# Moving the extra expert blocks of a mixture layer from the end into the middle of the expert steps

### What does this kernel compute?

```python
def hier_moe(xn, w_rg, b_rg, w_re, b_re, w_gate, w_up, w_down):
    xf = xn.reshape(-1, D_MODEL)
    lg = (xf @ w_rg) + b_rg
    p_grp = jax.nn.softmax(lg, axis=-1)
    g_star = jnp.argmax(lg, axis=-1)                       # 1 of 4 groups
    le = ((xf @ w_re) + b_re).reshape(-1, N_GROUPS, EXP_PER_GROUP)
    le_g = jnp.take_along_axis(le, g_star[:, None, None], axis=1)[:, 0]
    top_v, top_i = lax.top_k(le_g, TOP_K_IN_GROUP)         # 2 of 8 experts of the group
    w_tok = jax.nn.softmax(top_v, axis=-1) * jnp.take_along_axis(p_grp, g_star[:, None], axis=1)
    eid = g_star[:, None] * EXP_PER_GROUP + top_i
    comb = jnp.sum(jax.nn.one_hot(eid, N_EXPERTS) * w_tok[..., None], axis=1)
    hid = jax.nn.silu(jnp.einsum('nd,edf->nef', xf, w_gate)) * jnp.einsum('nd,edf->nef', xf, w_up)
    y = jnp.einsum('nef,efd->nd', hid * comb[..., None], w_down)
```

### What does the change do?

The places of the late experts are filled from the front: experts with one extra block stand in places 11, 12, 13 and so on, where they stood at the end before. The two steps of extra blocks are run as the 8th and the 10th of 18, where they were the 17th and 18th (and in the reverse order). Extra block n has the home of place 11 + n. The queue needs the owners of the first four extra blocks before its first late load, so these are computed ahead of the steps; the owners of the others only where more than four exist. The loads are issued in the order in which their homes come free. The two diagonal tiles used at the end are written after the first two steps' rows instead of ahead of them.

```diff
--- before.py
+++ after.py
@@ -129,7 +129,8 @@
 NBLK = NE + N_OVER
 NPAIR = NBLK // 2
 NUSUAL = NE // 2 + 2
-STEPS = list(range(NE // 2)) + list(range(NUSUAL - 1, NE // 2 - 1, -1))
+AHEAD = 11
+STEPS = list(range(7)) + [16, 7, 17] + list(range(8, 16))
 MAX_OVER = 2 * T // BR
 NOWHERE = 65536.0
 
@@ -357,7 +358,6 @@
         ROUTING = 6 * D
         xeT = [cut(ROUTING + 1024 * s, KD, P, base=mg_flat) for s in range(2)]
         cv_flat = cv[:, :, :].rearrange("p a b -> p (a b)")
-        AHEAD = 11
         EARLY, KEPT_ROOM, BESIDE = [ROUTING, ROUTING + 2 * D, mg_flat], [ROUTING + 2 * D, 2 * KD * T, mg_flat], [NT * (BR + 3 * NBLK), CC * T, cv_flat]
 
         def room(*shape, where=EARLY):
@@ -403,7 +403,7 @@
         so_far = room((NT + 1) * NE // 2).bitcast(BF16)
         e_no, n_over_words, shift, place64 = (room(NE, where=KEPT_ROOM) for n in range(4))
         n_over = n_over_words.bitcast(I32)
-        g_no, one_e, over_at, kept, may_keep, from_end, other_shift, moved, shift_less = (room(NE) for n in range(9))
+        g_no, one_e, over_at, kept, may_keep, late64, must_move, other_shift, moved = (room(NE) for n in range(9))
 
         def blocks_of(p):
             return STEPS[p] if p < NUSUAL else p
@@ -416,13 +416,15 @@
         assert HOMES_W == AHEAD
         KEPT = 2 * NUSUAL - NE
 
+        ALL_OWNERS = 3 + 2 * 6
+
         def block_of(x):
             return 2 * blocks_of(x // 2) + x % 2
 
         def home_w(x):
 
             over = block_of(x) - NE
-            return (NE - 1 - over if 0 <= over < KEPT and x < 2 * NUSUAL else x) % HOMES_W
+            return (block_of(x) if over < 0 else AHEAD + over if x < 2 * NUSUAL else x) % HOMES_W
 
         def in_home(x):
             return [y for y in range(x) if home_w(y) == home_w(x)]
@@ -787,9 +789,9 @@
             asked = {}
 
             def next_gate_up(x):
-                asked[x] = used, e = placed(x) if x < NE else over(x)
+                asked[x] = used, e = over(x) if block_of(x) >= NE else placed(block_of(x))
                 freed(x, 1)
-                if x < NE:
+                if used is None:
                     gate_up(x, e)
                     return
                 sp.nop(nofuse=True)
@@ -810,17 +812,14 @@
                 with sp.Else():
                     sp.sem_inc(s_wd[home_w(x)], 16)
 
-            sp.wait_ge(s_eid, 1)
-            for x in range(HOMES_W, 2 * NUSUAL):
-                if x == NE:
-                    sp.wait_ge(s_eid, 3)
-                next_gate_up(x)
-                if x - 2 >= HOMES_W:
-                    next_down(x - 2)
-            next_down(2 * NUSUAL - 2)
-            next_down(2 * NUSUAL - 1)
+            sp.wait_ge(s_eid, 3)
+            asks = [(in_home(x)[-1], x, next_gate_up) for x in range(2 * NUSUAL) if in_home(x)]
+            asks += [(in_home(x)[-1] + 2, x, next_down) for x in range(2 * NUSUAL) if in_home(x)]
+            for _, x, ask in sorted(asks, key=lambda one: one[:2]):
+                ask(x)
             more = more_blocks(sp)
             with sp.If(more < NE):
+                sp.wait_ge(s_eid, ALL_OWNERS)
                 for x in range(2 * NUSUAL, 2 * NPAIR):
                     _, e = over(x)
                     freed(x, 1)
@@ -1776,7 +1775,7 @@
             merged_out(0)
             scaled(0)
             first, second = firsts_seconds[:, 0, :], firsts_seconds[:, 1, :]
-            for t, x in ((lg[:, :, 0:NG], 0.0), (lg[:, :, NG:8], NEG), (best, 0.0), (best_g, 0.0), (firsts_seconds, 0.0), (so_far[:, 0:NE], 0.0), (may_keep[:, 0:HOMES_W], 0.0), (may_keep[:, HOMES_W:], float(BR)), (one_e, 1.0), (ones_b, 1.0)):
+            for t, x in ((lg[:, :, 0:NG], 0.0), (lg[:, :, NG:8], NEG), (best, 0.0), (best_g, 0.0), (firsts_seconds, 0.0), (so_far[:, 0:NE], 0.0), (may_keep[:, 0:HOMES_W], 0.0), (may_keep[:, HOMES_W:], 1.0), (must_move[:, 0:HOMES_W], float(BR)), (must_move[:, HOMES_W:], 0.0), (one_e, 1.0), (ones_b, 1.0)):
                 V.memset(t, x)
             V.memset(kept_run, 0.0)
             st.do(V.memset(run, 0.0))
@@ -1787,7 +1786,7 @@
             for g in range(NG):
                 V.memset(g_no[:, g * EPG:(g + 1) * EPG], float(g))
             V.tensor_scalar(over_at, e_row, -1.0, float(BR * (NE - 1)), ALU.mult, ALU.add)
-            V.tensor_scalar(from_end, e_no, -1.0, float(NE - 1), ALU.mult, ALU.add)
+            V.tensor_scalar(late64, may_keep, float(BR), None, ALU.mult)
             V.tensor_copy(block_id[:, 0:NE], e_no)
             V.tensor_scalar(block_id[:, NE:NBLK], blocks, float(NE), None, ALU.add)
             for n in range(2):
@@ -1824,17 +1823,18 @@
             at, total = slot(J_POS)[:, 0:NT * NE], slot(J_POS)[:, 512:512 + NE]
             st.do(V.tensor_scalar(n_over, total, -1.0, 0.0, ALU.add, ALU.max))
             st.do(V.tensor_scalar(n_over, n_over, 6, None, ALU.arith_shift_right))
-            st.mark(V.tensor_tensor_scan(run[:, 1:], one_e, n_over, 0.0, ALU.mult, ALU.add))
-            st.do(V.scalar_tensor_tensor(kept, n_over, 1.0, may_keep, ALU.is_equal, ALU.mult))
+            st.mark(V.scalar_tensor_tensor(kept, n_over, 1.0, may_keep, ALU.is_equal, ALU.mult))
+            st.do(V.tensor_tensor_scan(run[:, 1:], one_e, n_over, 0.0, ALU.mult, ALU.add))
             st.mark(V.tensor_tensor_scan(kept_run[:, 1:], one_e, kept, 0.0, ALU.mult, ALU.add))
-            st.mark(V.scalar_tensor_tensor(other_shift, run[:, 0:NE], float(BR), over_at, ALU.mult, ALU.add))
-            st.do(V.tensor_tensor(moved, kept, from_end, ALU.mult))
-            st.mark(V.tensor_scalar(other_shift, other_shift, kept_run[:, NE:NE + 1], None, ALU.add))
-            st.do(V.tensor_tensor(moved, moved, kept_run[:, 0:NE], ALU.subtract))
-            st.mark(V.scalar_tensor_tensor(shift_less, kept_run[:, 0:NE], 2.0, other_shift, ALU.mult, ALU.subtract))
-            st.do(V.tensor_tensor(place64, moved, e_row, ALU.add))
-            st.do(V.scalar_tensor_tensor(shift_less, kept, 1.0 / BR, shift_less, ALU.mult, ALU.mult))
-            st.mark(V.tensor_tensor(shift, other_shift, shift_less, ALU.add))
+            st.do(V.scalar_tensor_tensor(other_shift, run[:, 0:NE], float(BR), over_at, ALU.mult, ALU.add))
+            st.mark(V.scalar_tensor_tensor(place64, kept_run[:, 0:NE], -float(BR), e_row, ALU.mult, ALU.add))
+            st.do(V.scalar_tensor_tensor(other_shift, must_move, kept_run[:, NE:NE + 1], other_shift, ALU.mult, ALU.add))
+            st.mark(V.scalar_tensor_tensor(place64, late64, kept_run[:, NE:NE + 1], place64, ALU.mult, ALU.add))
+            st.do(V.scalar_tensor_tensor(shift, other_shift, -float(BR * (NE - 1 - AHEAD)), kept, ALU.add, ALU.mult))
+            st.mark(V.scalar_tensor_tensor(moved, kept_run[:, 0:NE], float(BR), place64, ALU.mult, ALU.subtract))
+            st.do(V.tensor_tensor(shift, other_shift, shift, ALU.subtract))
+            st.do(V.scalar_tensor_tensor(moved, moved, float(BR * AHEAD), kept, ALU.add, ALU.mult))
+            st.do(V.tensor_tensor(place64, place64, moved, ALU.add))
             st.do(V.tensor_tensor(by_tile(at_place), by_tile(at), place64.unsqueeze(1).to_broadcast([P, NT, NE]), ALU.add))
             give(V.scalar_tensor_tensor(by_tile(jump), by_tile(at), float(BR), shift.unsqueeze(1).to_broadcast([P, NT, NE]), ALU.is_ge, ALU.mult), J_POS)
             result_of(dve, J_POS)
@@ -1868,25 +1868,27 @@
             st.do(V.tensor_reduce(moved[:, 0:late], expert_at, AX.X, ALU.add))
             V.tensor_copy(eid[:, 2 * N_OVER + HOMES_W:], moved[:, 0:late]).then_inc(s_eid, 1)
 
-            def owners_of_blocks():
-
-                by_block = lambda x: x.unsqueeze(1).to_broadcast([P, N_OVER // 2, NE])
-                st.do(V.tensor_tensor(shift, shift, place64, ALU.add))
-                st.mark(V.tensor_scalar(missing, blocks, run[:, NE:NE + 1], float(NE), ALU.is_ge, ALU.mult))
-                st.mark(V.tensor_scalar(resident[:, 0:KEPT], blocks[:, 0:KEPT], float(BR), kept_run[:, NE:NE + 1], ALU.mult, ALU.is_lt))
-                st.do(V.tensor_scalar(shift, shift, 1.0 / BR, -float(NE - 1), ALU.mult, ALU.add))
-                st.do(V.tensor_tensor(place64, shift, n_over, ALU.add))
-                for half in range(2):
-                    n = slice(half * N_OVER // 2, (half + 1) * N_OVER // 2)
-                    number = blocks[:, n].unsqueeze(2).to_broadcast([P, N_OVER // 2, NE])
-                    st.mark(V.tensor_tensor(owner, by_block(shift), number, ALU.is_le))
-                    st.do(V.tensor_tensor(ended, by_block(place64), number, ALU.is_le))
-                    st.do(V.tensor_tensor(owner, owner, ended, ALU.subtract))
-                    st.do(V.tensor_tensor(owner, owner, by_block(e_no), ALU.mult))
-                    st.do(V.tensor_reduce(owners[:, n], owner, AX.X, ALU.add))
-                st.do(V.scalar_tensor_tensor(missing[:, 0:KEPT], resident[:, 0:KEPT], float(NE), missing[:, 0:KEPT], ALU.mult, ALU.add))
-                V.tensor_copy(eid[:, 0:N_OVER], missing).then_inc(s_eid, 1)
```

(37 more changed lines are left out.)

### Where does the old version spend its time?

How to read it: one execution, slowest core, us unless ns; L and a number is a source line. 1 busy time by engine, 2 the same in 40 slices (tenths; PEclk the granted TensorE clock), 3 DMA queues, 4 the chain that set the end, 5 groups by cost and what they waited for, 6 DMA issues and landing times.

```text
span 821.4 us, 11732 instructions
## 1 busy us (share of the span) xinstructions
PE 770.2 (94%) x4540; PEld 540.2 (66%) x4540; DVE 377.6 (46%) x813; ACT 198.4 (24%) x432; POOL 168.7 (21%) x268
## 2 busy tenths in 40 slices
PE   5999999999899989999999999999999898997865
PEld 3657778878666667777767777774457855564431
DVE  2201999894488869103026532322236634221116
ACT  3000112131466651215226530000010112221213
POOL 2348548030000015000025220011000212321010
PEclk9999999999999999999999999999998999999886
DMA  9786545178000016522135359408008689998547
GB/s 311 169 30 190 156 104 150 47 224 271 1 1 2 1 37 172 180 77 52 51 92 166 105 159 324 197 1 294 26 33 307 248 287 411 406 401 340 176 146 246
DMA packets 90338, 135.32 MB, mean 165 GB/s; under 512 B 29477, under 2 KB 64449, under 8 KB 89119
## 3 DMA queue, kind: packets, MB, share of 16 engines
q1 hardware_dynamic: 74559, 97.74, 35.8%
q0 software_dynamic: 11104, 32.71, 13.8%
q10 hardware_dynamic: 4616, 4.08, 1.6%
HBM read 127.80 MB, written 20.61 MB: 181 GB/s over the span
## 4 chain that ended last, share of the span: by engine, by line
PE 83%; DVE 7%; DMA 5%; SPq 1%; issue 1%; ACT 1%; ACTq 0%; DVEq 0%; POOL 0%; POOLq 0%
PE ps L1975 18%; PE ps L2167 15%; PE ps L2429 7%; PE ps L2507 7%; PE ps L1999 5%; PE ps L2075 4%; PE ps L2523 3%; PE ps L2210 2%; DMA mgT<-w_up 2%; PE ps L2185 2%; PE ps L2198 2%; PE ps L2457 2%; DMA arena<-yscratch 2%; PE ps L2497 2%; PE ps L2271 1%; PE ps L2053 1%
## 5 line engine op out<-in xcount | busy, mean ns | idle before, releaser
L2167 PE MATMUL ps<-xT,keep 128*128 128x288 f32 x512 | 126.9, 407 | 0.8 <-ACT h L1243 0.5
L2167 PEld LDWEIGHTS ps<-xT,keep 128*128 128x128 f32 x512 | 96.5, 190 | 27.4 <-ACT h L1243 0.9
L1975 PE MATMUL ps<-xT,arena 128*128 128x288 f32 x384 | 95.6, 408 | 1.1 <-DVE keep L1525 1.1
L1975 PEld LDWEIGHTS ps<-xT,arena 128*128 128x128 f32 x384 | 72.1, 190 | 20.7 <-issue 1.3
L1432 DVE SCALAR_TENSOR_TENSOR cv<-keep,cv 128x512 f32<-128x512 f32 x120 | 83.6, 746 | 1.4
L2429 PE MATMUL ps<-arena,xT 128*128 128x512 f32 x128 | 55.4, 592 | 0.0
L2507 PE MATMUL ps<-keep,mgT 128*64 128x256 f32 x224 | 43.2, 398 | 2.9 <-DMA mgT<-w_up 2.9
L1017 POOL TENSOR_SCALAR keep<-keep,pmod 128x64 f32<-128x64 f32 x16 | 7.8, 508 | 176.2 <-PE ps L2210 120.0
L2429 PEld LDWEIGHTS ps<-arena,xT 128*128 128x128 f32 x128 | 24.2, 190 | 29.3 <-issue 29.2
L1999 PE MATMUL ps<-mgT,xT 128*128 128x512 f32 (+1 forms) x128 | 43.4, 498 | 0.0
L1062 POOL DMA_INDIRECT yscratch<-cv,slots_of x18 | 18.1, 1004 | 99.9 <-PE ps L2497 67.5
(11 more groups left out here) (436 smaller groups left out, 1339.9 us busy)
## 6 DMA issues: line engine op xcount, KB each, us to landing
keep<-w_in SPq DMA_DIRECT2D x16, 512.0 KB, 3.9
arena<-w_down SPq DMA_DIRECT2D x15, 512.0 KB, 15.9
keep<-w_gate SPq DMA_DIRECT2D x12, 512.0 KB, 11.4
keep<-w_up SPq DMA_DIRECT2D x12, 512.0 KB, 16.0
arena<-w_gate SPq DMA_DIRECT2D x12, 512.0 KB, 7.9
arena<-w_up SPq DMA_DIRECT2D x12, 512.0 KB, 10.0
h<-x_prompt SPq DMA_DIRECT2D x8, 512.0 KB, 5.8
arena<-w_in SPq DMA_DIRECT2D x8, 512.0 KB, 8.2
```

The costliest lines, as they stand in the source:

```text
L1975: last = mm(tokens(j)[:, b, :], weights(k), halves(x[:, k, :])[:, b, :], start=k == 0, stop=k == n_k - 1)
L2167: last = mm(out[:, 0:half], wmg[n // 2 % 3][:, k, :], xT[:, k, (n % 2) * half:(n % 2 + 1) * half], start=k == 0, stop=k == KD - 1, skip_gr ...
```

### How long did it take before?

| what | us |
|---|---|
| time, median of 3 runs | 820.5 |
| time of the profiled execution | 823.19 |
| its span | 821.4 |
| TensorE busy | 770.2 (94%) |
| VectorE busy | 377.6 (46%) |
| first gate matmuls of the expert steps | 656.33 |
| last gate matmuls begin | 780.35 |
| longest wait of L2507 for arena<-w_up | 4.3 |
| wait of L2507 for mgT<-w_up | 2.9 |
| wait of L2513 for VectorE, longest | 2.2 |

### Faster or slower?

Slower: a run takes 1.3% more time than it did.

The changed kernel takes 829.8 us (median of 4, 828.6 to 831.7), the kernel before 820.0 us (median of 4, 817.9 to 820.7); the ratio is 1.0126, 95% interval 1.0098 to 1.0154. It is slower, and outside the range that was given. The profiled executions are 823.19 us before and 830.03 us after, with spans of 821.4 and 828.3 us. The traces thus explain 6.9 us, while the medians differ by 9.8: the profiled execution of the kernel before was 3.2 us slower than its median, that of the kernel after only 0.2 us.

The account below looks back on a forecast made before the run. The prediction took TensorE to pace undisturbed expert steps at 6.47 us. Its sum was 820.5 - 13.0 - 2.3 + 0.4 + 12.5 = 818.1 us; it predicted 818 us, range 809 to 825.

Parts of the forecast that it names:

- the late waits would go: In the late expert steps, 13.0 us lost waiting for weight transfers would go, as middle extra blocks give later experts transfer time.
- computing fewer owners, ahead of the steps, wins 2.3 us: In the fourth step, computing the owners of extra blocks lost 2.3 us over two pitches; this was expected to go.
- the longer position arithmetic costs 0.4 us: On VectorE, the longer position arithmetic was expected to add about 0.4 us.
- the fourth extra block's load lands near 723 us: Load needed in the tenth step, behind about thirteen others at 400 GB/s, lands near 723 us; TensorE waits about 10 us.
- a term of 12.5 us with the slow matmuls: At the tenth step, TensorE waits about 10 us and runs slow for 2.5 us more: 12.5 us added.
- The stated way to slower: Fourth extra block's load takes 20 us from release near 710, landing at 731; wait 18 us, time 827 us; slower: 0.26.
- resident weights cost nothing: Three of the four extra blocks find resident weights; the sum held no added time for them.
- transfers have slack behind the extra blocks: Behind the tenth step's wait for the fourth extra block's load, transfers have slack; no further wait was added.

### Why was the prediction wrong?

**The main cause.** Three of the four extra blocks find their expert's weights in place; the fourth has to load them, and the change put it one step behind the step that frees the buffer for them (its home). Its load can't be asked for before the ninth step's gate and up matmuls end, near 718.6 us, and it then stands behind weight transfers issued before it, while the transfers run at about 404 GB/s; it lands at 734.2 us and the tenth step waits 12.8 us for it. With this load alone left out the kernel took 814.3 us instead of 829.8. Asked for ahead of two pairs of gate and up loads it landed after 6.0 us instead of 13.7, and the kernel took 823.6 us.

**That the late waits would go: right.** The prediction took off 13.0 us for the last steps; 12.97 us went, and steps 11 to 18 all run at the pitch of 6.47 us (the last one 6.07). The 13.0 us were read from an execution of 823.2 us and taken off a median of 820.5. Whether the median execution loses as much there no trace shows; about 2.4 us of the miss lie between these two.

**That computing fewer owners, ahead of the steps, wins 2.3 us: about right.** The stretch from step 3 to step 5 is 1.97 us shorter. No run changed this part alone.

**That the longer position arithmetic costs 0.4 us: not settled.** The first step is 0.94 us later in the trace, but that start varies by 2.8 us between the profiled runs, so neither size nor direction is confirmed.

**That the fourth extra block's load lands near 723 us: the step that failed.** The wait was named, and its size was wrong. The prediction counted 24.4 MB (eleven experts, three gate and up pairs, 4 MB of token rows) at 400 GB/s, which is 61 us and so a start near 662 us, and made of it a wait of 10 us and a term of 12.5 us with the slow matmuls. The load landed at 734.2 us, 11 us later; steps 8 and 10 together lost 20.8 us, and these 8.3 us over the term are most of the 11.7 us between forecast and result. The count of the loads was right: the queue issued fourteen gate and up pairs and eleven down loads from 661 to 720.5 us, 20.4 MB. Two things beside it were not. The transfers were thin at first: from 661.1 to 677 us they moved 4.2 MB where 400 GB/s would have moved 6.3, which is 5 us; part of that comes from the change's own order of issue, whose price no run tested. And 27.3 MB had moved when the load landed, 2.9 MB more than counted, or 7 us: 1.7 of the 2.1 MB issued behind the load were through as well, and the token rows were 5.1 MB and not 4. The stated way to slower, a landing at 731 us with the time at 827, came close. It had a release near 710 us and 20 us from there; measured were a release at 718.6 us and 15.5 us from there, and, with the eighth step's wait taken away, a release at 712.6 us and 21.6 us.

**That resident weights cost nothing: missed.** The eighth step, whose weights were all in place, waited 5.0 us for the engine that issues the loads. That engine says "resident" in its place in the order, behind issues that had become slow: the down load just ahead of the second signal took 2.25 us to issue. With the slow matmuls behind the wait the step lost 6.46 us. This did not add to the end time, though it stands in the chain: with these signals given ahead of the loads, that step lost nothing, the fourth block's load landed at the same 734.18 us, the tenth step waited 18.8 us instead of 12.8, and the time was 828.2 us. It became worth 3.0 us (814.3 to 811.3) once the fourth block's load was left out.

**That transfers have slack behind the extra blocks: right in the kernel as changed, but not a rule.** From 735 to 745 us they ran at 63 to 100 GB/s, after TensorE had stood still. With the fourth block's load left out TensorE did not stand still there, and the later steps still kept the pitch; but then 1.57 MB less had to be moved. Where the wait was taken away by moving the work, with every load kept, the shortage reappeared: with the second pair of extra blocks as step 12 the wait, 11.0 us, was at step 15 and the time 829.8 us; with another home for the fourth extra block it was 7.5 us at step 13 and the time 823.3 us. In each, the load that was released last before its need was issued 7.9 or 4.6 us after the release and landed 18.7 or 18.6 us after that, with 16 us of room. Whether any placing of this one load beats 820 us was not found; none of those tried with nothing left out did.

### What carries over to other kernels?

When transfers are saturated, ask of every load how long it is from the release of its buffer to its use, and compare that with the time from the release to the landing under load (here 15.5 to 26.6 us, the delay of the issue included), not with its size over the bandwidth; any load with less room than that is a wait. Work that needs no transfer helps only if it doesn't hold the buffers that later transfers need, and a user in the middle delays the next user of the same buffer. When a wait is removed and the time stays, look whether the next wait ends at the same instant: then both were waiting for one landing.

### What did the runs show of the hardware that was not expected?

The issue order decides much of a load's latency. The same 512 KB load took 6.0 us when issued at 719.5 us with two gate and up pairs behind it, and 13.7 us when issued at 720.5 us with them ahead. The Trainium skill (DMA: Bandwidth & Descriptors, Queues, rings and completion order) says that on each DMA engine descriptors are consumed in ring order; the two runs agree with that.

Issuing itself slows while the transfers run at 400 to 410 GB/s: issues that take 0.33 us elsewhere took 2 to 4 us (two down loads 4.46 us together), and whatever else the issuing engine has to say waits with them. With the signals ahead of those issues the 5.0 us wait was gone.

A wait of TensorE costs more than its length. The granted clock was 0.50 from 727 to 731 us, which is 1.2 of 2.4 GHz, after TensorE had stood idle since about 721.5; the 32 gate and up matmuls behind the wait took 5.11 us instead of 3.67, and 6.65 us behind the 7.5 us wait in the run with the other home. The Trainium skill (TensorE: Matmul & The Clock Gate, Part 1: The HAM clock gate) gives 1.2 GHz for an array that has been idle and 2.4 GHz for a busy one; the trace agrees.
